# Per-layer embedding products and their copies moved ahead of the convolution half of the output projection, in a fused HGRN2 / convolution / mixture-of-experts layer

**Profile.** How to read it: one execution, slowest core, us unless ns; L and a number is a source line. 1 busy time by engine, 2 the same in 40 slices (tenths; PEclk the granted TensorE clock), 3 DMA queues, 4 the chain that set the end, 5 groups by cost and what they waited for, 6 DMA issues and landing times.

```text
span 1212.3 us, 14743 instructions
## 1 busy us (share of the span) xinstructions
PE 1121.8 (93%) x5871; PEld 459.8 (38%) x5871; DVE 384.6 (32%) x833; ACT 234.4 (19%) x375; POOL 39.9 (3%) x23
## 2 busy tenths in 40 slices
PE   5999989999999999898989898989898989999986
PEld 4775655433333333232323232323232323233343
DVE  4558985631322212121212121313030303121234
ACT  3431124502020111111111111120202021111024
POOL 2450000100000000000000000000000000000000
PEclk9999989999999999999999999999999999999988
DMA  9913023699999999999999999999999999999901
GB/s 273 380 40 140 16 84 142 267 393 431 425 431 426 431 427 430 428 429 429 427 431 425 431 426 430 426 431 427 430 428 429 430 427 431 425 431 426 424 16 39
DMA packets 44057, 430.73 MB, mean 355 GB/s; under 512 B 4885, under 2 KB 8933, under 8 KB 19359
## 3 DMA queue, kind: packets, MB, share of 16 engines
q1 hardware_dynamic: 39016, 425.42, 84.1%
q10 hardware_dynamic: 5015, 4.95, 1.3%
HBM read 428.53 MB, written 1.83 MB: 355 GB/s over the span
## 4 chain that ended last, share of the span: by engine, by line
PE 67%; DMA 27%; DVE 3%; ACT 2%; issue 1%; SPq 0%; ACTq 0%; DVEq 0%
PE ps L775 34%; DMA ring<-in_w_gate_up 24%; PE ps L481 7%; PE ps L471 5%; PE ps L735 5%; PE ps L794 4%; PE ps L699 4%; DMA ring<-in_w_down 2%; PE ps L709 2%; PE ps L784 1%; DMA ring<-in_w_in 1%; PE ps L505 1%; PE ps L743 1%; PE ps L545 1%; PE ps L563 1%
## 5 line engine op out<-in xcount | busy, mean ns | idle before, releaser
L775 PE MATMUL ps<-ring,arena 128*64 128x512 f32 x2048 | 466.6, 598 | 19.4 <-DMA ring<-in_w_gate_up 19.4
L794 PE MATMUL ps<-ring,arena 128*64 128x512 f32 x1024 | 232.3, 598 | 31.2 <-DMA ring<-in_w_down 14.1
L775 PEld LDWEIGHTS ps<-ring,arena 128*64 128x64 f32 x2048 | 136.3, 136 | 296.2 <-issue 255.9
L794 PEld LDWEIGHTS ps<-ring,arena 128*64 128x64 f32 x1024 | 68.5, 136 | 171.7 <-issue 113.3
L1683 DVE TENSOR_TENSOR acc<-ps,acc 128x512 f32<-128x512 f32 x64 | 44.3, 692 | 212.7 <-PE ps L735 212.7
L1569 DVE CAST arena<-cst 96x128 bf16 (+1 forms) x17 | 3.8, 222 | 273.4 <-PE ps L775 273.4
L1100 ACT COPY arena<-ps 128x512 f32<-128x512 f32 x32 | 18.8, 586 | 328.8 <-PE ps L784 328.8
L481 PE MATMUL ps<-ring,arena 128*128 128x512 f32 x140 | 65.3, 622 | 0.0
L471 PE MATMUL ps<-arena,ring 128*128 128x288 f32 x256 | 64.2, 409 | 0.9 <-DMA ring<-in_w_in 0.9
L735 PE MATMUL ps<-arena 128*128 128x512 f32 x128 | 63.5, 618 | 0.0
L1588 DVE TENSOR_TENSOR arena<-ps,par 128x256 f32<-128x256 f32 x68 | 25.5, 417 | 119.3 <-PE ps L775 118.4
(11 more groups left out here) (265 smaller groups left out, 795.3 us busy)
## 6 DMA issues: line engine op xcount, KB each, us to landing
ring<-in_w_gate_up SPq DMA_DIRECT2D x128, 2048.0 KB, 24.4
ring<-in_w_down SPq DMA_DIRECT2D x64, 2048.0 KB, 23.1
ring<-in_w_in SPq DMA_DIRECT2D x5, 2048.0 KB, 20.0
ring<-in_w_out SPq DMA_DIRECT2D x2, 2048.0 KB, 15.5
ring<-in_w_in SPq DMA_DIRECT2D x2, 1024.0 KB, 13.4
arena<-in_w_ple_gate ACTq DMA_DIRECT2D x2, 768.0 KB, 5.2
arena<-in_w_ple_gate ACTq DMA_DIRECT2D x1, 1280.0 KB, 9.1
acc<-in_x_prompt SPq DMA_DIRECT2D x2, 512.0 KB, 4.6
```

Of the source, the lines that this page charges most:

```text
L775: t = mm(ps[h * 64:h * 64 + 64, G + 2 * e + g, :], xT[:, 2 * kk + c, e * 64:e * 64 + 64], w[:, c, lo:lo + 512], start=False, stop=(kk == 3 ...
L794: t = mm(ps[n * 64:n * 64 + 64, PP + e, :], hidT[:, 4 * e + c, half * 64:half * 64 + 64], w[:, c, n * 512:(n + 1) * 512], start=(half == 0 ...
```

**Timings so far.**

| what | value |
|---|---|
| time, median of 3 runs | 1214.12 us (1210.55 to 1215.3) |
| profiled execution: own time, span | 1214.12 us, 1212.3 us |
| TensorE busy | 1121.8 us, 93% of the span |
| VectorE busy | 384.6 us, 32% |
| ScalarE busy | 234.4 us, 19% |
| mean granted clock | 0.987 |
| moved by DMA | 430.73 MB, mean 355 GB/s |
| DMA share and rate from 290 to 1150 us | 1.01 of the 16 engines, 428 to 429 GB/s |
| chain of waits, by engine | PE 67%, DMA 27%, DVE 3%, ACT 2%, issue 1% |

**Task.**

```python
h = rmsnorm(x, norm_mix)
q, fz, inp, g, u_a, u_b = split(h @ w_in)                 # w_in 1024 x 3072
o = hgrn2_scan(...) ; o = rmsnorm(o) * silu(g)            # 4 heads of 128
c = depthwise_conv31(u_a * sigmoid(u_b)) + conv_b
c = silu(layernorm(c))                                    # 512 channels
x = x + concat([o, c]) @ w_out                            # 1024 x 1024
x = x + moe(rmsnorm(x))                                   # 32 experts, top 4, 1024 -> 2048 -> 1024
x = x + sigmoid(rmsnorm(x) @ w_ple_gate) * (pe @ w_ple)   # pe: 288 x 256, w_ple 256 x 1024
y = rmsnorm(x)
```

**Modification.** Four of the six `w_ple` blocks are computed before the convolution half of the output projection, in PSUM banks 3 and 4, which the LayerNorm's sums have left by then. Two of them are copied out by ScalarE ahead of its sigmoids, two (the 32-row block in four pieces, and one full block) by VectorE between the normalised channels (`cn_ready`) and the products that make the convolution half (`mixc_ready`). The fifth block follows the router at once, the sixth the positions. Besides, the second half of `out_first(0)` now stands ahead of the mean's product, and `turn_outputs(2)` and `out_first(1)` ahead of the variance's product.

```diff
-        PL_BANK = (1, 2, 5, 7, 6, 7)
-        PL_ORDER = (0, 1, 3, 2, 4, 5)
+        PL_BANK = (3, 4, 3, 4, 7, 6)
...
-            out_first(0, [0])
+            out_first(0)
...
             t.then_inc(S["mean_mm"], 1)
-            out_first(0, [1])
+            turn_outputs(2)
+            out_first(1)
...
             t.then_inc(S["var_mm"], 1)
-            turn_outputs(2)
-            out_first(1)
             out_first(2)
 
+            pe.wait_ge(full[2], 32)
+            pe.wait_ge(S["cvar"], 1)
...
+            for i in range(4):
+                if i >= 2:
+                    pe.wait_ge(S["pl_ready"][i - 2], 1)
+                per_layer(i)
+
...
+                if b == 1:
+                    for i in (2, 3):
+                        pe.wait_ge(S["pl_ready"][i], 1)
                 if b:
                     turn_rows(b - 1)
...
             router(2)
-            pe.wait_ge(full[2], 32)
-            for i in PL_ORDER[:4]:
-                per_layer(i)
+            per_layer(4)
 
             pe.wait_ge(S["msk_ready"], 1)
...
             t.then_inc(S["pos_mm"], 1)
-            per_layer(4)
-            pe.wait_ge(S["pl_ready"][3], 1)
             per_layer(5)
...
             pe.wait_ge(S["xs_l"], NB)
-            pe.wait_ge(S["pl_ready"][2], 1)
             gather(0)
...
             fn(croot, croot, ACT.Sqrt).then_inc(S["csqrt"], 1)
+            act.wait_ge(S["gated"], NB)
...
+            per_layer(0)
+            per_layer(1)
             for cc in range(H):
                 act.wait_ge(S["cn_ready"], cc + 1)
                 fn(csq[:, cc, :], cacc[:, cc, 0:T], ACT.Sigmoid).then_inc(S["csig_ready"], 1)
...
             copy(xssb[DEC:2 * DEC, :], mtmp)
-            act.wait_ge(S["gated"], NB)
-            for i in PL_ORDER[:4]:
-                per_layer(i)
             low(1)
             low(2)
...
+            dve.wait_ge(S["gated"], NB)
+            dve.wait_ge(S["pl_mm"], 3)
+            for q in range(4):
+                ins = V.tensor_copy(ple3[0:DEC, 2, q * P:(q + 1) * P], ps[q * DEC:(q + 1) * DEC, 3, 0:P])
+            ins.then_inc(S["pl_ready"][2], 1)
+            dve.wait_ge(S["pl_mm"], 4)
+            V.tensor_copy(ple3[:, 0, W:2 * W], ps[:, 4, :]).then_inc(S["pl_ready"][3], 1)
             for cc in range(H):
                 dve.wait_ge(S["csig_ready"], cc + 1)
                 V.tensor_tensor(mixT[:, 4 + cc, :], cv[:, cc, :], csq[:, cc, :], ALU.mult
                                 ).then_inc(S["mixc_ready"], 1)
```

More of the change, by code:

```diff
@@ L603, in _, with out_first @@
             wout = [slot(6 + n).rearrange("p (c n) -> p c n", c=DC) for n in range(2)]
-            def out_first(b, halves=range(2)):
+            def out_first(b):
                 if b == 0:
@@ L608, in out_first @@
                 pe.wait_ge(S["mixa_copied"], b + 1)
-                for n in halves:
+                for n in range(2):
                     row_block(mixT, wout[n], b, X_BANK[b][n], range(4), DC - 1)
-            out_first(0, [0])
+            out_first(0)
             pe.wait_ge(S["tail_ready"], 2)
@@ L717, in _ @@
             pe.wait_ge(S["gat_ready"], 1)
-            for i in (0, 1, 4, 5):
-                pe.wait_ge(S["pl_ready"][i], 1)
+            pe.wait_ge(S["pl_ready"][4], 1)
+            pe.wait_ge(S["pl_ready"][5], 1)
             for b in range(NB):
@@ L999, in _ @@
             fn(croot, croot, ACT.Sqrt).then_inc(S["csqrt"], 1)
+            act.wait_ge(S["gated"], NB)
             def per_layer(i):
                 n, b = divmod(i, NB)
-                act.wait_ge(S["pl_mm"], PL_ORDER.index(i) + 1)
+                act.wait_ge(S["pl_mm"], i + 1)
                 rows_out(lambda rows, cols, x: copy(ple3[rows, b, cols], x), PL_BANK[i], b, n
                          ).then_inc(S["pl_ready"][i], 1)
+            per_layer(0)
+            per_layer(1)
             for cc in range(H):
```

**After the run.** Change in run time: +0.56%.

The changed kernel took 1220.62 us, median of 7 runs (1218.82 to 1222.33), against 1214.64 us before (1210.55 to 1216.2, 7 runs): a ratio of 1.0056, 95% interval 1.0038 to 1.0076. The profiled execution took 1219.33 us, its span is 1217.5 us, its mean granted clock 0.983 (0.987 before). A second comparison of the same two kernels gave 1.0067 (1.0044 to 1.0089).

What follows compares the result with a forecast made beforehand. From 290 us weight streaming bounds the expert loop, so only its start moves the end: +5.8 us before the convolution half, -1.4 us after the router, +4.4 us and a little for clock. Forecast 1218.8 us, range 1213.5 to 1223.0.

Steps and rivals of the forecast that it cites:

- That TensorE had no room there: Ahead of the output projection's convolution half, TensorE is nearly the bound, with one short wait of 1.11 us.
- +4.5 us for the moved products: Before the convolution half: the four moved blocks cost 5.9 us of TensorE and fill only the 1.11 us wait.
- a stall behind VectorE's copy of the fourth block: Before the convolution half: VectorE copies the fourth block first, stalling TensorE a further 1.3 us, by estimate.
- the late LayerNorm as an aggravation: Reordering puts 7 us of projection ahead of the variance, so the LayerNorm comes some 6 us later.
- The gain behind the router: After the router: blocks taking TensorE 6.78 + 0.65 us leave, but beside VectorE's top-4 chain, so 1.4 us comes back.
- a slower clock: After the router: new idle time slows TensorE's clock, adding a little to the +4.4 us sum.
- the whole late start: At the expert loop, bound by weight streaming: the end moves by what the loop's start moves.
- the bound of 0.5%: Whole kernel's time: chances 0.05 faster by over 0.5%, 0.61 within 0.5%, 0.34 slower by over 0.5%.
- The way to the other side: Gaps absorb more moved work, VectorE causes no stall, expert loop starts 4 us earlier than summed: 1213 us, no slower.

**Why the prediction was nearly right on the time, and where one step missed.**

**The main cause.** The kernel is 6 us slower because TensorE reaches the convolution half of the output projection 5.9 us later, 27.95 us after the output projection's first matmul where it had been 22.09 us, and because nothing is won back behind the router, where another 2.5 us are lost. The expert loop, which lasts the same in both kernels within 0.4 us (927.06 and 926.70 us to the first product behind it), passes a late start on. The stretch behind the loop gave back 1.5 us in the profile.

**That TensorE had no room there: right, and the size as forecast.** The prediction had +4.5 us for the moved products against one short wait of 1.11 us, and 1.3 us for a stall behind VectorE's copy of the fourth block, +5.8 us in all. The profile has +5.86 us, with that stall at 1.15 us. That the figures meet within 0.1 us is in part luck, since the prediction's own terms, 5.9 us of products less 1.11 us of wait, give 4.8 and not 4.5 us, and so 6.1 us in all. Measured, from the first moved product to the convolution half it was 7.51 us, stall included, and the way there was 1.65 us shorter than before, mostly since the wait of 1.11 us was gone and the projection's first 16 products took 7.32 us in one piece and not 4.16 and 3.59 us in two.

**What carries it: less clear-cut than the prediction had it.** It charged nearly all to the 5.9 us of moved products, with the late LayerNorm as an aggravation. The runs show two changes that each cost the whole amount and do not add. With only the sums' products put late and the blocks left after the router, the kernel took 1219.87 us, ratio 1.0052 (1.0033 to 1.0071): TensorE waited 4.38 us for the LayerNorm, and the clock, which had dropped in that wait, stretched the next 32 matmuls from 14.00 to 17.04 us. With only the blocks put early it took 1219.83 us, ratio 1.0046 (1.0030 to 1.0062): 7.51 us of blocks and stall stood on the path. With both, the blocks fill the gap that the late sums make and the convolution half runs in 14.00 us at a clock of 1.00, so most of one price is paid inside the other. The changed kernel with the four blocks left out altogether still took 1219.98 us, ratio 1.0059 (1.0041 to 1.0077), although about 1 us of its wait came from a table load of ScalarE that the change had moved. In the time, the late sums are enough for the whole loss, and so are the early blocks.

**The gain behind the router: this step missed.** The prediction counted 1.4 us back, with a little to lose by a slower clock. The ceiling was about right: the kernel before with the blocks left out entirely took 1213.44 us, ratio 0.9990 (0.9978 to 1.0002), and its stretch from the convolution half to the expert loop was 1.05 us shorter. In their old place the blocks ran while VectorE made the top-4 mask, and without them TensorE waited 4.94 us for it. But in the changed kernel that stretch became longer, 43.93 us against 41.43, and 44.01 us in a second profile: 2.5 us lost, a miss of 3.9 us. The prediction had named the slower clock, but had given it only "a little". One part of the loss is that clock. With the blocks behind the router it was back at 1.00 some 3 us into them; without them it stayed at 0.50 from the router to the end of the gather. The last 32 router products took 4.62 us and not 2.83, the gather's twice six large products 2.72 and 2.62 us and not 1.47 and 1.46. Two filler blocks that nobody reads, put behind the router, brought the clock back by the positions and the stretch to 41.63 us, in spite of the added work; in the time they gained 0.9 us, too little to tell from nothing. The order of the work does not settle by itself how long the low clock lasts. In the kernel before without the blocks it was back at 1.00 by the gather, behind the fifth block, which stands right ahead of the gather there. And with the blocks early but the sums in their old places, where TensorE's order from the convolution half on is that of the changed kernel, it was at 1.00 from about 226.5 to 230.3 us and at 0.50 again for most of the gather. What decides between these courses, no run shows.

The other part is a meeting of two engines. VectorE's comparison that builds the choice of experts (128x384, two inputs in SBUF) took 2.49 us in the changed kernel and 0.56 us before. It started at 220.95 us, behind the slow router, 0.04 us behind a GpSimd subtraction that ran from 220.91 to 223.02 us; the comparison ended 0.42 us after it. Before, it started 0.46 us ahead of that subtraction, and a later VectorE subtraction met it instead and took 1.93 us, not 1.23. So VectorE lost 1.93 us in the comparison and won 0.70 us in the subtraction, 1.2 us net. The Trainium skill's page "SBUF — State Buffer", section "Who interferes with whom", says that a VectorE instruction with two SBUF inputs contends with a GpSimd instruction that reads SBUF, and that the order of issue decides who waits; three profiles with the late start and five with the early one agree.

The two parts cannot be added. The filler blocks took away the slow positions and gather and left the meeting: 41.63 us. The kernel with the blocks early and the sums in their old places had no meeting, slightly faster router products (3.83 us) and most of its gather at the low clock: 41.95 us. Either way about 2 us of the 43.93 come back. With neither, in the kernel before without the blocks, it is 40.38 us.

**The sum.** +5.86 and +2.5 us give +8.4 us for the start of the expert loop, where the prediction had +4.4 us. The prediction let the whole late start reach the end. Not all of it did: the stretch behind the expert loop, whose work is unchanged, took 53.75 us and not 55.21, with TensorE's clock at 0.83 and not 0.66 between 5 and 15 us into it (1.00 and 52.16 us in a second profile). The time moved by 6.0 us (1220.62 against 1214.64) in one comparison, by 7.5 us (1220.38 against 1212.88) in another. That it lies only 1.8 us above the likeliest 1218.8 us, inside the stated range of 1213.5 to 1223.0 us, is in part luck: the gain counted behind the router was a loss, and a shorter last stretch, which nobody had forecast, took some of that back. The ratio of 1.0056 lies above the bound of 0.5% that the prediction held more likely not to be passed, and its interval, 1.0038 to 1.0076, has the bound inside.

**The way to the other side** asked for TensorE's gaps to take in the moved work, no stall behind VectorE, and a loop start 4 us earlier. None came: there was one gap of 1.1 us, the stall was 1.15 us, and behind the router time was lost.

**What stays open.** The medians of all kernels with late sums or early blocks lie between 1219.73 and 1220.62 us, while their loop starts differ by up to 2.9 us in the profiles. The profiles show where such differences can go: in the three with the latest starts the stretch behind the loop took 52.1 to 53.8 us, in the other three 55.3 to 55.4 us, so that from the output projection's first product to the end they differ by 2.3 us only, and not in the order of their loop starts. Whether that is a rule or chance is not shown. With one or two profiles of each, and executions of one kernel that lie 1.9 to 6.2 us apart, the split of the 6 us between clock, late sums and blocks is read from the traces, and the times do not confirm it.

**What to carry to other kernels.**

Work that nobody awaits is free only where its engine would wait; before moving it, look for that wait in the new place, and ask what it fills in the old one: here four blocks of products were free beside VectorE's top-4 chain (leaving them out gained 0.1%, within the error), and in the changed kernel, without them there, TensorE's clock stayed at 0.50 through what followed. Products that start another engine's long chain, as the LayerNorm's sums do, belong ahead of work that nobody awaits: here, put behind 7 us of projection more, they cost 0.5% by themselves. And where a reordering shifts one engine by a microsecond, look at pairs that may now run at once, as a VectorE and a GpSimd instruction did here.

**What the runs showed of the hardware.**

- A wait of TensorE can be paid twice. After 4.38 us of idle time the granted clock was 0.50 from about 190 us to 196 us, and 32 matmuls took 17.04 us instead of 14.00, so the wait's price was 3.0 us more than its length. After 5.39 us of idle time in another kernel the same matmuls took 16.64 us.
- TensorE can be busy for most of a stretch and stay at the lower clock. In the changed kernel from 214 to 224 us it was busy 8.33 of 10 us with transposes, narrow products and four wide ones, at a clock of 0.50 throughout. In the kernel before, the clock rose from 0.50 to 1.00 some 3 us into back-to-back 128x512 products, with the filler blocks nearly 5 us into them, and behind the 4.38 us wait after 6 us of them.
- The same work can take 3 us more or less by the course of the clock alone: the stretch behind the expert loop took 55.21 us with a mean clock of 0.66 between 5 and 15 us into it, 53.75 us with 0.83 and 52.16 us with 1.00.
- A VectorE instruction with two inputs in SBUF that starts 0.03 to 0.04 us behind a GpSimd one of 2.1 us waits nearly all of it out: 2.49, 2.50 and 2.50 us in three profiles, 0.56 us in the five in which it was 0.45 us ahead.
